# Four corners of the array for a triangular inverse, and seven block products for the gate chunks

### Which function is being tuned?

```python
u = _rms_norm(h, g_pre[i]).astype(w_in.dtype)            # (256, 1024)
cols = u @ w_in[i]
gate_a = cols[..., A_COLS + RW_COLS:A_COLS + RW_COLS + D_MODEL]
gate_b = cols[..., A_COLS + RW_COLS + D_MODEL:]
y_a = _moba_attention(qa, ka, va, rel_bias) * jax.nn.silu(za)
y_b, z_b = _rwkv7_time_mix(b_cols, ...)                  # the recurrence below, for 8 heads of width 64
y_b = y_b * jax.nn.silu(z_b)
merged = jax.nn.sigmoid(gate_a) * (y_a @ p_a[i]) + jax.nn.sigmoid(gate_b) * (y_b @ p_b[i])

def step(state, inp):
    r_t, w_t, k_t, v_t, a_t, b_t = inp
    sa = jnp.einsum('bhvk,bhk->bhv', state, a_t)
    state = state * w_t[:, :, None, :] + sa[..., None] * b_t[:, :, None, :] + v_t[..., None] * k_t[:, :, None, :]
    return state, jnp.einsum('bhvk,bhk->bhv', state, r_t)
```

### Which lines change?

The identity is folded into the masks and into the scores, so that `x` and `xT` of a level are copied out of their banks where they were added before, one bank by VectorE and one by ScalarE. The heads of a set are split over two banks. From `xT` of level 1 on, half of the heads have their output on the other half of the partitions than their input (`CROSSED`).

The gate projections become, for each pair of weight chunks, seven block products of four matmuls each (`first` to `seventh`), over halves of the tokens, of the inner dimension and of the columns. GpSimd makes the sums of weight blocks and VectorE the sums of activation blocks; both engines' sums of results are in VectorE's and ScalarE's `gate`. The two first steps stand in the last level of the inverse, the others in gaps 1, 3, 5, 7, 9, 10 and 11. The sigmoids follow in gaps 9, 10 and 11. `yb` lends room for the activation sums, and the room of `bT` and `kT` holds the weight sums.

```diff
...
+        if n:
+            sq[f"low{n}"] = sq[f"low{n}"] | (row == col)
+    sq["up0"] = sq["low0"].T | (row == col)
...
-GATE_GAPS = [0, 1, 3, 5, 7, 9, 10, 11]
-RAW_GATES = 5
+GATE_GAPS = {1: [(0, "second"), (0, "sixth")], 3: [(0, "seventh"), (0, "third")], 5: [(0, "fourth"), (1, "first")],
+             7: [(1, "fifth"), (1, "second")], 9: [(1, "sixth"), (1, "seventh")], 10: [(1, "third")], 11: [(1, "fourth")]}
+HALVES, TURNS, INNER = (slice(0, 2), slice(2, 4)), (slice(0, 4, 2), slice(1, 4, 2)), (slice(0, 4, 3), slice(1, 3))
+HEADS_AT, HEADS_MOVED = {1: HALVES, 2: TURNS, 3: HALVES, 4: TURNS, 5: HALVES}, {1: TURNS, 2: INNER, 3: INNER, 4: INNER, 5: HALVES}
+CROSSED = {1: [0, 0, 0, 0], 2: [0, 1, 0, 1], 3: [0, 0, 1, 1], 4: [0, 1, 0, 1], 5: [0, 0, 1, 1], 6: [0, 0, 0, 0]}
...
+    early, late = slice(0, P), slice(P, SEQ)
+    lo, hi = slice(0, KD // 2), slice(KD // 2, KD)
+    a11, a12, a21, a22 = uT[:, lo, late], uT[:, hi, late], uT[:, lo, early], uT[:, hi, early]
+    rows_mixed, s3 = as_tiles(yb[:, 0, :]), as_tiles(yb[:, 1, :])
+    weights_mixed = f.weights_of_seven
+
+    def gate_blocks(i):
+        return [core.view(chunks[f"gate{2 * i + c}"])[:, tiles, :] for tiles in (lo, hi) for c in (1, 0)]
+
+    def gate_rows(i):
+        return [gates[:, tt, (2 * i + c) * BANK:(2 * i + c + 1) * BANK] for tt, c in ((1, 1), (1, 0), (0, 1), (0, 0))]
...
+        x = weights_mixed
+        pool.wait_ge(*banks.ready(J["k", NT - 1, 1]))
+        for i in range(2):
+            b11, b12, b21, b22 = gate_blocks(i)
+            for c in range(2):
+                core.wait_weights(pool, chunks[f"gate{2 * i + c}"])
+            if i:
+                pool.wait_ge(*banks.ready(J[0, "fourth"]))
+            less_by_tiles(pool, x, b12, b11).then_inc(weights_summed, 1)
+            pool.wait_ge(weights_summed, 4 * i + 1)
+            less_by_tiles(pool, b12, b22, b12).then_inc(weights_summed, 1)
+            pool.wait_ge(*banks.ready(J[i, "fifth"]))
+            less_by_tiles(pool, x, b22, x).then_inc(weights_summed, 1)
+            pool.wait_ge(*banks.ready(J[i, "sixth"]))
+            pool.wait_ge(weights_summed, 4 * i + 3)
+            less_by_tiles(pool, x, b21, x).then_inc(weights_summed, 1)
...
-        def products(j, tt, left, right):
-
-            banks.enter(pe, j)
-            for h in range(AH):
-                for own in half:
-                    mm = pe.matmul(banks(j)[own, head(h)], left[own, tt, h, :], right[own, tt, h, :], start=True, stop=True)
-                    if h == 0 and own is half[0]:
-                        core.give_weights_back(mm)
-            banks.fill(mm)
-
-        def level(n):
-            for tt in range(NT):
-                if n == 1:
-                    pe.wait_ge(inverse_begun, tt + 1)
-                else:
-                    pe.wait_ge(*banks.left(J["x", n - 1, tt]))
-                products(J["first", n, tt], tt, f.scores[:, :, :, 0, :], f.x)
-            if n in beside:
-                item(*beside[n])
-            for tt in range(NT):
-                pe.wait_ge(*banks.left(J["first", n, tt]))
+        def products(name, n, left, right, sets, at, to):
+
+            for i in range(2):
+                banks.enter(pe, J[name, n, i])
+            for tt, a4, b in itertools.product(range(NT), range(2), range(2)):
+                for i in range(2):
+                    four = range(4)[sets[i]][b]
+                    h, place = 4 * a4 + four, head(4 * tt + 2 * a4 + b)
+                    for c in range(2):
+                        rows, cols = half[c ^ at[four]], half[c ^ to[four]]
+                        mm = pe.matmul(banks(J[name, n, i])[cols, place], left[rows, tt, h, :], right[rows, tt, h, :], start=True,
+                                       stop=True)
+                        if (tt, a4, b, i, c) == (0, 0, 0, 0, 0):
+                            core.give_weights_back(mm)
+                    if (tt, a4, b) == (NT - 1, 1, 1):
+                        banks.fill(mm)
+
+        def first_of_level(n):
+            if n == 1:
+                pe.wait_ge(inverse_begun, NT)
+            else:
+                for i in range(2):
+                    pe.wait_ge(*banks.left(J["x", n - 1, i]))
+            products("first", n, f.scores[:, :, :, 0, :], f.x, HEADS_AT[n], CROSSED[1], CROSSED[n])
+
+        def rest_of_level(n):
+            for i in range(2):
+                pe.wait_ge(*banks.left(J["first", n, i]))
                 if n > 1:
-                    pe.wait_ge(*banks.left(J["xT", n - 1, tt]))
-                if n < 5:
-                    products(J["x", n, tt], tt, f.xT, f.work)
-                products(J["xT", n, tt], tt, f.work, f.xT)
+                    pe.wait_ge(*banks.left(J["xT", n - 1, i]))
+            if n < 5:
+                products("x", n, f.xT, f.work, HEADS_AT[n], CROSSED[n], CROSSED[1])
+            products("xT", n, f.work, f.xT, HEADS_MOVED[n], CROSSED[n], CROSSED[n + 1])
...
+        def gate_step(i, name):
+            b11, t3, b21, b22 = gate_blocks(i)
+            if name == "first":
+                core.wait_weights(pe, chunks[f"gate{2 * i + 1}"])
+                left, right = a11, b11
+            elif name == "fifth":
+                pe.wait_ge(weights_summed, 4 * i + 1)
+                pe.wait_ge(rows_summed, 4 * i + 1)
+                left, right = rows_mixed, weights_mixed
+            elif name == "second":
+                left, right = a12, b21
+            elif name == "sixth":
+                pe.wait_ge(weights_summed, 4 * i + 3)
+                pe.wait_ge(rows_summed, 3 * i + 3)
+                left, right = rows_mixed, weights_mixed
+            elif name == "seventh":
+                pe.wait_ge(weights_summed, 4 * i + 2)
+                pe.wait_ge(rows_summed, 2)
+                left, right = s3, t3
+            elif name == "third":
+                pe.wait_ge(rows_summed, 3 * i + 4)
+                left, right = rows_mixed, b22
+            else:
+                pe.wait_ge(weights_summed, 4 * i + 4)
+                left, right = a22, weights_mixed
+            banks.enter(pe, J[i, name])
+            banks.fill(part_product(core, pe, J[i, name], left, right))
+            if name in ("third", "fourth"):
+                core.spent(chunks[f"gate{2 * i + (name == 'fourth')}"])
...
-        for n in range(1, 6):
-            level(n)
+        for n in range(1, 5):
+            first_of_level(n)
+            item(*beside[n])
+            rest_of_level(n)
+        first_of_level(5)
+        gate_step(0, "first")
+        gate_step(0, "fifth")
+        rest_of_level(5)
+        right_side(0)
+        logits(0)
         for g in range(CHUNKS):
-            right_side(g)
+            if g:
...
+        for n in range(1, 5):
+            copy(J["x", n, 1], of_heads(f.x, HEADS_AT[n][1]), in_bank(J["x", n, 1]))
+            copy(J["xT", n, 1], of_heads(f.xT, HEADS_MOVED[n][1]), in_bank(J["xT", n, 1]))
+            if n in (3, 4):
+                j, tt = J[beside[n]], beside[n][1]
+                banks.leave(nc.scalar.activation(f.az[:, tt, :], banks(j)[:, :], ACT.Silu), j)
...
+        def gate(i, name):
+            c11, c12, c21, c22 = gate_rows(i)
+            j = J[i, name]
             act.wait_ge(*banks.ready(j))
-            out = gates[:, tt, c:c + BANK]
-            if n < RAW_GATES:
-                banks.leave(nc.scalar.copy(out, banks(j)[:, :]), j)
-            else:
-                banks.leave(nc.scalar.activation(out, banks(j)[:, :], ACT.Sigmoid), j)
+            if name == "first":
+                nc.scalar.copy(c11, banks(j)[:, :])
+            banks.leave(nc.scalar.copy(c21 if name == "first" else c22, banks(j)[:, :]), j)
+
+        def raise_gates(last, out):
+            act.wait_ge(*banks.left(J[last]))
+            nc.scalar.activation(out, out, ACT.Sigmoid).then_inc(gates_ready, 1)
 
         def gap(i):
             if i < AH:
                 soft(i)
+            for step in GATE_GAPS.get(i, ()):
+                if step[1] in ("first", "fifth"):
+                    gate(*step)
             if i == AH + 1:
-                act.wait_ge(*banks.left(J[gate_items[RAW_GATES - 1]]))
-                for out in (gates[:, 0, 0:DM], gates[:, 1, 0:DM], gates[:, 0, DM:DM + BANK]):
-                    nc.scalar.activation(out, out, ACT.Sigmoid).then_inc(gates_ready, 1)
-            if i in GATE_GAPS:
-                gate(GATE_GAPS.index(i))
+                for tt in range(NT):
+                    raise_gates((0, "fourth"), gates[:, tt, 0:DM])
+                c11, c12, c21, c22 = gate_rows(1)
+                raise_gates((1, "second"), c11)
+                raise_gates((1, "seventh"), c22)
+            if i == AH + 2:
+                raise_gates((1, "third"), gate_rows(1)[1])
+            if i == AH + 3:
+                raise_gates((1, "fourth"), gate_rows(1)[2])
...
+        def row_sum(n, out, left, right, op):
+            if n > 2:
+                dve.wait_ge(rows_summed, n - 1)
```

(136 more changed lines are left out.)

13 lines of the change are left out of this document (3 added, 10 removed).

### Where does the old version spend its time?

How to read it: one execution, slowest core, us unless ns; L and a number is a source line. 1 busy time by engine, 2 the same in 40 slices (tenths; PEclk the granted TensorE clock), 3 DMA queues, 4 the chain that set the end, 5 groups by cost and what they waited for, 6 DMA issues and landing times.

```text
span 1729.7 us, 25456 instructions
## 1 busy us (share of the span) xinstructions
PE 1695.7 (98%) x11014; PEld 833.6 (48%) x11014; DVE 481.2 (28%) x889; ACT 297.7 (17%) x589; POOL 265.4 (15%) x283
## 2 busy tenths in 40 slices
PE   8999999999999999999999999999999999999997
PEld 4586664455654454556654433444443334444332
DVE  3633325233643227447332000110110101111012
ACT  1210221134321010244202011020110201102011
POOL 0210000042558850236000000000000000000000
PEclk9999999999999999999999999999999999999999
DMA  9742125644333344443749999999999999999996
GB/s 331 264 151 99 50 74 184 230 142 154 108 136 129 139 178 181 162 152 127 296 181 380 422 421 424 419 426 419 376 416 419 426 420 422 421 410 395 419 420 290
DMA packets 114018, 484.85 MB, mean 280 GB/s; under 512 B 15828, under 2 KB 24421, under 8 KB 89966
## 3 DMA queue, kind: packets, MB, share of 16 engines
q1 hardware_dynamic: 106544, 466.53, 68.0%
q0 software_dynamic: 3056, 10.88, 1.7%
q10 hardware_dynamic: 4302, 5.75, 1.0%
HBM read 477.08 MB, written 8.15 MB: 281 GB/s over the span
## 4 chain that ended last, share of the span: by engine, by line
PE 89%; DMA 8%; DVE 1%; ACT 1%; issue 0%; POOL 0%; SPq 0%; ACTq 0%; DVEq 0%; POOLq 0%
PE bank L3344 23%; PE bank L1299 19%; PE bank L1311 14%; PE bank L3408 8%; PE bank L3360 7%; PE bank L3418 4%; DMA ring<-in_moe_w_up 3%; DMA ring<-in_moe_w_down 2%; PE bank L550 2%; PE bank L1322 2%; PE bank L625 2%; PE bank L3376 2%; DMA ring<-shift_rows 1%; DMA shift_rows<-ring 1%; PE bank L1940 1%; PE bank L3256 1%
## 5 line engine op out<-in xcount | busy, mean ns | idle before, releaser
L3344 PE MATMUL bank<-ring,work 128*64 128x512 f32 x1400 | 397.6, 601 | 7.4 <-DMA ring<-in_moe_w_up 7.4
L1299 PE MATMUL bank<-ring,work 128*128 128x512 f32 (+3 forms) x944 | 387.2, 566 | 2.2 <-ACT work L1536 1.3
L1299 PEld LDWEIGHTS bank<-ring,work 128*128 128x128 f32 x944 | 174.5, 191 | 189.7 <-issue 172.7
L3344 PEld LDWEIGHTS bank<-ring,work 128*64 128x64 f32 x1400 | 125.1, 138 | 205.3 <-issue 204.6
L1311 PE MATMUL bank<-ring,work 128*128 128x512 f32 (+1 forms) x458 | 194.0, 577 | 0.0
L3344 PE MATMUL bank<-work 128*64 128x512 f32 x392 | 172.7, 594 | 0.0
L3408 PE MATMUL bank<-ring,work 128*64 128x512 f32 x704 | 156.8, 595 | 4.6 <-DMA ring<-in_moe_w_down 4.6
L1311 PEld LDWEIGHTS bank<-ring,work 128*128 128x128 f32 x458 | 86.3, 190 | 98.7 <-issue 96.9
L3360 PE MATMUL bank<-ring,work 128*32 128x256 f32 x1736 | 125.4, 380 | 0.0
L3502 POOL DMA_DIRECT2D expert_rows<-work x7 | 3.6, 521 | 763.9 <-DVE work L3564 604.5
L3408 PEld LDWEIGHTS bank<-ring,work 128*64 128x64 f32 x704 | 49.6, 137 | 100.7 <-issue 99.7
(11 more groups left out here) (473 smaller groups left out, 1635.0 us busy)
## 6 DMA issues: line engine op xcount, KB each, us to landing
ring<-in_moe_w_down SPq DMA_DIRECT2D x43, 2048.0 KB, 17.8
ring<-in_moe_w_gate SPq DMA_DIRECT2D x26, 2048.0 KB, 20.9
ring<-in_moe_w_up SPq DMA_DIRECT2D x24, 2048.0 KB, 17.9
ring<-in_w_in SPq DMA_DIRECT2D x20, 2048.0 KB, 9.0
ring<-in_moe_w_up SPq DMA_DIRECT2D x25, 1536.0 KB, 11.2
ring<-in_moe_w_gate SPq DMA_DIRECT2D x23, 1536.0 KB, 13.8
work<-in_moe_w_down SPq DMA_DIRECT2D x12, 2048.0 KB, 16.7
work<-in_moe_w_up SPq DMA_DIRECT2D x8, 2048.0 KB, 22.2
```

What stands on the lines that cost most here:

```text
L1299: mm = pe.matmul(banks(j)[:, 0:width], x[:, k0 + kt, tt * P:(tt + 1) * P], w[:, kt, c0:c0 + width], start=first and n == 0, stop=last and ...
L3344: mm = pe.matmul(out[rows, :], xgT[:, q * tiles + k, 0:64], w[n][:, k, cols], start=(q == 0 and k == 0), stop=last)
```

### What were the times without the change?

| what | value |
|---|---|
| time, median of 3 runs (range) | 1729.57 us (1727.83 to 1730.17) |
| profiled execution, its time and its span | 1731.53 us, 1729.7 us |
| PE busy | 1695.7 us, 98% of the span |
| DVE / ACT / POOL busy | 28% / 17% / 15% |
| chain that ended last, by engine | PE 89%, DMA 8%, DVE 1%, ACT 1% |
| matmuls of the inverse (L625) | 115.7 to 172.3 us |
| matmuls of the chunk chain with its gaps | 172.3 to 267.7 us |
| 114 to 173 us: DVE busy, ACT busy, POOL busy | 20.5, 4.1, 0.0 us |
| 173 to 240 us: DVE busy, ACT busy, POOL busy | 21.1, 15.5, 0.0 us |
| chunk of `w_in`, 2048 KB, issue to landing (median) | 9.0 us |
| first wait of the merge stage for ACT (L1536) | 1.27 us of PE idle |

### What happened to the run time?

New time over old: 0.9918, so faster.

| | before | changed |
|---|---|---|
| median of 4 runs (range), us | 1729.81 (1727.83 to 1730.17) | 1715.29 (1710.25 to 1720.53) |
| ratio, 95% interval | | 0.9918, 0.9903 to 0.9933 |
| profiled span, us | 1729.7 | 1713.8 |
| first small product of the inverse, us | 115.75 | 115.18 |
| first `p_a` product of the merge stage, us | 270.31 | 252.26 |

The changed kernel is faster by 14.5 us. The stage that was changed is shorter by 154.56 - 137.08 = 17.5 us in the profiled executions. It also began 0.6 us earlier, and the spans differ by 15.9 us, so a part of the stage's gain is lost behind it.

The account below looks back on a forecast made before the run. TensorE was taken to set the pace. Gains of 11.7 (inverse), 1.3 (hole) and 7.1 (gates) less 2.0 (stalls) and 0.9 (end) make 17.2 us: 1729.6 - 17.2 = 1712.4 us, range 1708 to 1719.

Parts of the forecast that it names:

- Forecast 11.7 us: In the inverse, 384 of 448 small products cross to idle corners: 768 records go from 30.0 to 14.7 ns, 11.7 us gone.
- Evictions: In the inverse, VectorE's passes of 0.69 us, half of them taken by ScalarE, just fit under the halved batches.
- The hole of 1.33 us: Ahead of the inverse's last level, gate products fill TensorE's 1.33 us hole; counted as 1.3 us gained.
- The gates: In the gate projections, 64 products become 56: eight of 0.883 us, 7.1 us gone.
- Stalls: Between levels of the inverse and in the gaps, an allowance of 2 us lost.
- the strongest way to a slower kernel: GpSimd sums and late weight chunks hold up the gaps by 28 us; kernel about 1740 us; chance of slower 0.03.
- The end: At the stage's end, the last gate's sum and sigmoid delay ScalarE's copies, on which the next stage waits: 0.9 us lost.
- That the gain reaches the end: Everything after the stage, the expert weights' stream too, starts relative to it, so the 17.2 us should reach the kernel's end.

### Why the prediction held, and where its terms were off

The forecast was 1712.4 us, a gain of 17.2 us. The kernel took 1715.3 us, within the stated range of 1708 to 1719 us, and 1714.9 us in a second timing. The stage meant here reaches from the first small product of the inverse to the first product of the merge stage; it went from 154.56 to 137.08 us.

- **The main cause of the faster kernel is that the small products of the inverse now use all four 64x64 corners of the array.** With the crossing of heads taken out alone, a batch of 96 small products (192 records) went from 3.03 us back to 5.75 us, the stage from 137.08 to 147.04 us, and the kernel took 1726.4 us. Forecast 11.7 us, measured 10.65 us (27.02 us for the inverse's products without the crossing less 16.37 us with it). The term was sized with the pace of the score blocks, a batch that used all four corners before the change and takes 14.7 ns a record; the crossed batches run at 15.8 ns, and the last set of 64 records at 17.0 ns (1.09 us). The step was right, and slightly too large. The Trainium skill, "TensorEngine Tiling (Array Packing)", section Tiling Modes, lists 64x64 as four independent tiles, each tied to its input and output partitions. The trace agrees: 5.75 us with products that stay on their own half, 3.03 us once half of them change it.
- **Evictions don't bind the faster inverse.** Evictions are the copies that empty the banks. The forecast was that VectorE's 0.69 us passes just fit once ScalarE takes half of them. They do: the chain of waits has no piece in the inverse in which TensorE waited for them. The same page of the Trainium skill, section PSUM Bottleneck, says that the copies out of PSUM may become the bottleneck after a fourfold speedup of TensorE and advises to use both engines for them. No run here put all of it on one engine in the faster inverse, so what the sharing is worth wasn't measured.
- **The hole of 1.33 us was not filled.** The forecast took this stretch of idle TensorE for a wait ahead of the inverse's last level, which gate products would cover, and that step was wrong. It lay behind the first 16 of the 64 records of the last set, and VectorE's last pass ahead of it had ended at 169.73 us, 1.14 us before TensorE went on at 170.87 us:

```profile
...
169.04 0.69 DVE L999 TENSOR_TENSOR ring<-bank,work 128x512 f32<-128x512 f32 x1 [0.24 <-PE bank L625]
...
170.87 1.61 PE L625 MATMUL bank<-ring 64*64 64x64 f32 x48 [1.33 <-issue]
...
```

A hole of 0.66 us in the middle of another batch stands in the changed kernel, in the one with plain gates and in the one with the later sigmoid; with no head crossed there was none. The step still gave 0.67 us, but not for its reason, which is luck.
- **The gates: forecast 7.1 us, measured 7.06 us of products**, eight matmuls of 512 columns fewer. With the gates plain and the crossing kept, the stage was 143.15 us, 6.1 us longer than the changed one.
- **Stalls: forecast 2.0 us, measured 0.2 us** between the first product of the chunk chain and its last gate product: 95.25 us before and 81.35 us after, and 7.07 us of the difference moved into the inverse, so 6.83 us were gained of 7.06 us. GpSimd's eight sums took 4.9 to 6.1 us each, close to the 6.3 us assumed, and all lay under other products, so the strongest way to a slower kernel, sums and late weights that hold up the gaps, didn't open.
- **The end: forecast 0.9 us, measured 0.8 us of idle time** (1.27 to 2.08 us ahead of the merge stage), since ScalarE waits for VectorE's last sum and raises the gate ahead of its copies. But **the forecast had no term for the clock**: in both profiled executions TensorE's granted clock fell to 1.2 GHz right behind that idle stretch, for about 3.5 us, and 40 records took 19.11 us in place of 17.43 us, so 1.7 us were gone. The changed kernel was 18.05 us ahead at the restart and 16.4 us behind the fall. With the last sigmoid behind the copies the idle stretch was 0.29 us, the clock stayed full there, and the kernel took 1713.1 us. That is 1.8 to 2.2 us less than the changed kernel, about what its stage is shorter by (1.8 us); a further 1.7 us for the clock doesn't show in the medians.
- **That the gain reaches the end** held. Behind the fall the changed kernel stays 16 to 17 us ahead, and 15.9 us at the end; the stream of expert weights starts 16.4 us earlier (772.32 us, before 788.70 us).

By terms the stage gained 10.65 + 0.1 + 0.67 + 7.06 - 0.2 - 0.8 = 17.5 us, where 0.1 us is what the inverse with no head crossed (27.02 us) has less than the one before without its hole (27.16 us). The forecast's 17.2 us came of a first term 1.0 us too large, a hole 0.6 us too large and an allowance for stalls 1.8 us too large, which nearly cancel: that the sum came so close to the stage's gain is in part luck. The medians gained less than the stage, 14.5 and 15.2 us. In the profiled executions the fall of the clock took 1.7 us of the difference. Whether it comes in the executions that weren't profiled no run shows, and these differ among themselves by more (1710.3 to 1720.5 us), so for the medians the rest stays open. Over the whole span the profiles have 12.3 us lost to half clock in the changed kernel and 9.6 us in the kernel before; 1.7 us of this difference is the fall at the start of the merge stage.

### What carries over to other kernels?

Count the corners of the array that a batch of 64x64 products keeps busy. If each product reads and writes its own half of the partitions, two of four are idle, and in a chain of products half of the problems can be carried with their output on the other half of the partitions, without a copy. Take the pace for it from a batch in the same kernel that already uses all four, leave some per cent (here it was 14.7 ns a record there and 15.8 ns in the new batches), and don't count a gap without a releaser as a wait that other work can fill.

Block products that trade matmuls for sums paid here, where engines with room had 8 us or more of other TensorE work to hide each sum of 4.9 to 6.1 us. Look at the last of them by itself: the sum behind the last product has nothing to hide under, so put work that the next stage waits for ahead of it in the queue.

### What did the runs show of the hardware?

- Two profiled executions of the changed kernel had the granted clock fall to 1.2 GHz behind an idle stretch of 2.07 and 2.08 us. Three other kernels, one profile each, with 2.06, 2.32 and 3.22 us of idle time at the same point of the work kept 2.4 GHz. The Trainium skill, "TensorE: Matmul & The Clock Gate", section Part 1, has 1.2 GHz as the idle state of the array and says that activity releases it. By that rule an idle stretch can bring the fall; the two falls agree with it, and the three stretches without one show that the idle time of a single stretch doesn't tell whether it comes.
- The same kernel fell to half clock behind a wait of 3.31 us for expert weights in one execution and kept full clock behind 3.23 us at the same place in another: 32 records took 8.78 us and 7.09 us. With plain gates the clock fell once at 82.5 to 86.5 us, where no idle stretch of the 20 us ahead was longer than 1.31 us.
- Four corners gave 1.90 times the pace of two (5.75 to 3.03 us for 192 records), not the full factor of two that the score blocks' 14.7 ns a record had promised. That products on different corners run side by side can be estimated from rows: a product of 512 columns takes 883 ns, so one of 64 columns would take some 110 ns by its columns, and the batches have one every 60 ns with two corners and every 31.6 ns with four.
- The small gap with no releaser stood at the same place in the kernels with the same inverse and moved when the inverse's code changed (0.66 to 1.61 us, and none with no head crossed), always in the middle of a run of small products. Two ScalarE instructions more, far behind it, went with a longer gap in both kernels: 1.61 us for 1.33 us before the change, 0.94 us for 0.66 us after it, one profile each. What it is wasn't found.
